# A two-layer encoder trunk: the products with seven instead of eight half blocks in both down projections, and their places in the last two output blocks

**Profile.** How to read it: one execution, slowest core, us unless ns; L and a number is a source line. 1 busy time by engine, 2 the same in 40 slices (tenths; PEclk the granted TensorE clock), 3 DMA queues, 4 the chain that set the end, 5 groups by cost and what they waited for, 6 DMA issues and landing times.

```text
span 2264.4 us, 33777 instructions
## 1 busy us (share of the span) xinstructions
PE 2254.7 (100%) x11036; PEld 1902.6 (84%) x11036; DVE 1559.0 (69%) x1892; ACT 1289.7 (57%) x1692; POOL 642.8 (28%) x1051
## 2 busy tenths in 40 slices
PE   9999999999999999999999999999999999999999
PEld 7888888988888888888888888898888888888887
DVE  6766775676767667665556678758767667678666
ACT  6655664565556555554444777556656556555444
POOL 1720001234343343412221000215344343432100
PEclk9999999999999999999999999999999999999999
DMA  8656335546676776766665555646876676778876
GB/s 277 207 197 205 134 123 177 177 152 220 217 224 210 225 218 215 223 208 201 202 204 186 186 186 169 203 140 204 250 223 214 220 222 214 221 226 237 271 225 198
DMA packets 150694, 464.70 MB, mean 205 GB/s; under 512 B 26656, under 2 KB 27552, under 8 KB 150608
## 3 DMA queue, kind: packets, MB, share of 16 engines
q1 hardware_dynamic: 121152, 423.55, 57.1%
q0 software_dynamic: 29312, 39.95, 6.5%
q10 hardware_dynamic: 144, 0.06, 0.0%
HBM read 433.17 MB, written 2.10 MB: 192 GB/s over the span
## 4 chain that ended last, share of the span: by engine, by line
PE 96%; DVE 2%; ACT 1%; issue 1%; DMA 1%; POOL 0%; SPq 0%; ACTq 0%; DVEq 0%
PE ps L475 47%; PE ps L480 23%; PE ps L433 10%; PE ps L437 5%; PE ps L418 2%; PE ps L454 2%; PE ps L1003 2%; PE ps L1005 1%; PE ps L816 1%; PE ps L1108 1%; PE ps L802 0%; DVE w_lo L407 0%; PE ps L896 0%; POOL u_t L2343 0%; DMA u_t<-z_t 0%
## 5 line engine op out<-in xcount | busy, mean ns | idle before, releaser
L379 DVE TENSOR_TENSOR w_lo<-raw,w_hi 128x1024 fp32r<-128x1024 f32 x704 | 875.8, 1247 | 585.2 <-ACT w_hi L373 582.6
L373 ACT ACTIVATE w_hi<-raw 128x1024 fp32r<-128x1024 f32 x703 | 741.6, 1059 | 719.3 <-PE ps L480 599.0
L475 PE MATMUL ps<-w_hi,xg_hl 128*128 128x512 f32 (+1 forms) x3392 | 832.1, 387 | 2.1 <-DVE xg_hl L1604 2.1
L475 PEld LDWEIGHTS ps<-w_hi,xg_hl 128*128 128x128 f32 x3392 | 631.3, 188 | 131.3 <-DVE xg_hl L1604 2.0
L480 PE MATMUL ps<-w_lo,xg_hl 128*128 128x512 f32 (+1 forms) x1696 | 449.4, 387 | 0.0
L480 PEld LDWEIGHTS ps<-w_lo,xg_hl 128*128 128x128 f32 x1696 | 316.4, 188 | 65.3 <-DVE w_lo L379 0.4
L475 PE MATMUL ps<-w_hi,a_hl 128*128 128x512 f32 x1464 | 364.5, 391 | 0.3 <-ACT kmem_tok L1240 0.2
L2343 POOL DMA_DIRECT2D u_t<-z_t x704 | 347.6, 502 | 2.8 <-issue 2.8
L475 PEld LDWEIGHTS ps<-w_hi,a_hl 128*128 128x128 f32 x1464 | 272.8, 188 | 57.5 <-issue 0.7
L480 PE MATMUL ps<-w_lo,a_hl 128*128 128x512 f32 x732 | 195.8, 389 | 0.0
L433 PE MATMUL ps<-xg_hl,w_hi 128*128 128x512 f32 x512 | 161.7, 397 | 0.0
(11 more groups left out here) (247 smaller groups left out, 2101.1 us busy)
## 6 DMA issues: line engine op xcount, KB each, us to landing
raw<-in_w_stream SPq DMA_DIRECT2D x775, 512.0 KB, 4.1
u_t<-z_t POOLq DMA_DIRECT2D x704, 34.0 KB, 3.4
t_in<-in_w_stream SPq DMA_DIRECT2D x24, 256.0 KB, 3.4
t_in<-in_w_stream POOLq DMA_DIRECT2D x24, 256.0 KB, 7.5
raw<-in_w_stream SPq DMA_DIRECT2D x14, 256.0 KB, 4.9
bias<-in_rel_bias POOLq DMA_DIRECT2D x4, 768.0 KB, 6.2
memT<-in_mem_t POOLq DMA_DIRECT2D x4, 512.0 KB, 6.2
gate_w<-in_gate_w POOLq DMA_DIRECT2D x4, 512.0 KB, 3.9
```

The source lines that it names most:

```text
L373: nc.scalar.activation(w_hi[:, s, :], raw[:, s, :], ACT.Copy).then_inc(hi_done, 1)
L379: nc.vector.tensor_tensor(w_lo[:, s, :], raw[:, s, :], w_hi[:, s, :].bitcast(F), ALU.subtract).then_inc(lo_done, 1)
L475: nc.tensor.matmul(ps[:, bank + tt, 0:n], a[:, k0 + k, tt * P:tt * P + P], w_hi[:, s, k * n:k * n + n], start=start and k == 0 and q == 0, ...
```

**Timings so far.**

| | before |
|---|---|
| time, median of 3 runs | 2266.58 us (2265.86 to 2281.33) |
| the profiled execution | 2266.04 us, span 2264.4 us |
| TensorE matmul busy | 2254.7 us (100%), 11036 matmuls |
| VectorE busy | 1559.0 us (69%) |
| ScalarE busy | 1289.7 us (57%) |
| chain that ended last | TensorE 96%, VectorE 2%, ScalarE 1%, issue 1%, DMA 1% |
| granted TensorE clock | 1.00 |
| DMA | 464.70 MB, mean 205 GB/s |

**Task.**

```python
def conv_ffn(h, w_up, conv_w, conv_b, w_down):
    u = causal_depthwise_conv(h @ w_up, conv_w, conv_b)
    val, gate = jnp.split(u, 2, axis=-1)
    return (jax.nn.gelu(gate) * val) @ w_down

x = x + conv_ffn(rms_norm(x, ffn_norm[layer]), ffn_w_up[layer], ffn_conv_w[layer],
                 ffn_conv_b[layer], ffn_w_down[layer])
```

**Change tried.** Layer 0's first two output blocks are now taken as a pair with six paired steps and 16 plain pairs. In layer 1 the first pair of blocks keeps its six steps, with another order of the plain pairs; the second has eight: one plain pair, then eight times a paired step and a plain pair, then five plain pairs. The buffers of the sums move (`t_in` of layer 0 lies where the up projection's normalized input was, `t_raw` has one buffer instead of two), and the loads of layer 0's down projection start behind a wait for the up projection. The diff, cut to its core:

```diff
-PAIRED = 6
-LAST_ORDER = [[("c", u) for u in range(6, 11)] + [x for j in range(4) for x in (("s", j), ("c", 11 + 2 * j), ("c", 12 + 2 * j))]
-              + [("s", 4), ("c", 19), ("s", 5), ("c", 20), ("c", 21)],
-              [("c", u) for u in range(6, 9)] + [x for j in range(6) for x in (("s", j), ("c", 9 + 2 * j), ("c", 10 + 2 * j))] + [("c", 21)]]
-FORMS_AT = [0, 2, 10]
+PAIR_ORDER = \
+    [[("c", u) for u in range(6, 12)] + [x for j in range(4) for x in (("s", j), ("c", 12 + 2 * j), ("c", 13 + 2 * j))]
+     + [("s", 4), ("c", 20), ("s", 5), ("c", 21)],
+     [("c", u) for u in range(6, 12)] + [x for j in range(4) for x in (("s", j), ("c", 12 + 2 * j), ("c", 13 + 2 * j))]
+     + [("s", 4), ("c", 20), ("s", 5), ("c", 21)],
+     [("c", 8)] + [x for j in range(8) for x in (("s", j), ("c", 9 + j))] + [("c", u) for u in range(17, 22)]]
+PAIRS = [sum(kind == "s" for kind, _ in order) for order in PAIR_ORDER]
+LAYER_FORMS = [PAIRS[0], max(PAIRS[1:])]
+FORMS_AT = [[0, 2, 14], [0, 2, 14, 40][:LAYER_FORMS[1] // 2]]
...
-        t_in = at("t_in", FFN + 2 * size([4, 4, RUN]), [2, UE])
-        t_raw = at("t_raw", XG + size([PAIRED, 4, 2, P]), [2, UE])
-        s_f = at("s_f", XG, [PAIRED, 4, 2, P])
-        s_hl = at("s_hl", XG, [PAIRED, 4, 2, P], R)
-        a_f = s_f[:, :, :, :, :].rearrange("p a (k t) h n -> p (a k) t h n", t=TT)
+        t_in = [at("t_in0", XG + size([PAIRS[0], 4, 2, P]), [2, UE]), at("t_in1", FFN + 2 * size([4, 4, RUN]), [2, UE])]
+        t_raw = at("t_raw", ZT, [UE])
+        s_f = [at(f"s_f{l}", XG, [LAYER_FORMS[l], 4, 2, P]) for l in range(2)]
+        s_hl = [at(f"s_hl{l}", XG, [LAYER_FORMS[l], 4, 2, P], R) for l in range(2)]
+        dn_sum = at("dn_sum", XG + size([PAIRS[0] - 1, 4, 2, P]), [COLS])
+        y_dn = at("y_dn", XG + size([PAIRS[0], 4, 2, P]), [TT, COLS])
+        a_f = [s_f[l][:, :, :, :, :].rearrange("p a (k t) h n -> p (a k) t h n", t=TT) for l in range(2)]
...
+            def down_units(l, c0, c1, steps):
+
+                for n in steps[:2]:
+                    sums_first(n, l)
+                for c in range(c0, c1):
+                    old = c - SLOTS
+
+                    sp.wait_ge(lo_done, SPLIT_OF.get(old, old + (EXTRA if l else 0)) + 1)
+                    for n in steps:
+                        if old in (RAW_OF[n], RAW_OF[n] + 1):
+                            sp.wait_ge(wsum_ready, 2 * n + 2)
+                        if c == RAW_OF[n] + 6 and n + 2 in steps:
+                            sums_first(n + 2, l)
+                    if c - 1 in RAW_OF.values():
+                        sp.dma_start(raw[:, c % SLOTS, COLS:UE], t["w_stream"][c, :, COLS:UE]).then_inc(raw_full[c % SLOTS], 16)
+                    else:
+                        unit(c % SLOTS, c)
+
+            units(4 * SLOTS, first["down0"])
+
+            sp.wait_ge(pe_unit, first["down0"])
+            rec0 = first["rec"] - EXTRA
+            down_units(0, first["down0"], rec0 + SLOTS, list(range(PAIRS[0])))
...
-            for n in range(2):
-                sums_first(n)
-            for c in range(first["down1"], N_UNITS):
-                old = c - SLOTS
-
-                sp.wait_ge(lo_done, SPLIT_OF.get(old, old) + 1)
-                for n, c0 in RAW_OF.items():
-                    if old in (c0, c0 + 1):
-                        sp.wait_ge(wsum_ready, 2 * n + 2)
-                    if c == c0 + 6 and n + 2 in RAW_OF:
-                        sums_first(n + 2)
-                if c - 1 in RAW_OF.values():
-                    sp.dma_start(raw[:, c % SLOTS, COLS:UE], t["w_stream"][c, :, COLS:UE]).then_inc(raw_full[c % SLOTS], 16)
-                else:
-                    unit(c % SLOTS, c)
...
+                if begin:
+                    if g == 2:
+                        pe.wait_ge(sum_done, 1)
+                    else:
+                        pe.wait_ge(up_out, TT * 2 * UP_ITER * (l + 1))
+                work = (((first_cols, a_part(0, 0), 4), (second_cols, a_part(1, 0), 0)),
+                        ((second_cols, s_part(3), 2),),
+                        ((first_cols, s_part(0), 5), (second_cols, s_part(2), 7)),
+                        ((first_cols, s_part(1), 6), (second_cols, a_part(1, 1), 1)))
+                for x, products in enumerate(work):
+                    pe.wait_ge(hi_done, e + x + 1)
+                    for cols, form, bank in products:
+                        product(e + x, cols, form, bank, begin and bank >= 4, False, False)
+                    pe.wait_ge(lo_done, e + x + 1)
+                    for cols, form, bank in products:
+                        done = product(e + x, cols, form, bank, False, end and bank >= 4, True)
+                    done.then_inc(pe_unit, 1)
...
+            def block_pair(g, value_there=None, freed=None):
+
+                for kind, u, e, n in GROUPS[g]:
+                    if kind == "s":
+                        paired(g, u, e, n)
+                        continue
+                    begin, end = u == PAIRS[g], u == TOK_DOWN - 1
+                    for b in range(2):
+                        if g == 2 and b and end:
+                            continue
+                        token_unit(pe, e + b, 2 * u, 2, a_hi, a_lo, 2 * b, begin, end, value_there if b == 0 else None,
+                                   (lambda tt, b=b: freed(2 * b + tt)) if freed and begin else None)
...
+                pe.wait_ge(proj_free, fblock["down0"] + 2)
+                block_pair(0, value_there)
+                for n in (2, 3):
+                    pe.wait_ge(dn_out, TT * (n - 1))
                     for u in range(TOK_DOWN):
-                        token_unit(pe, first["down0"] + TOK_DOWN * n + u, 2 * u, 2, a_hi, a_lo, 2 * (n % 2), u == 0, u == TOK_DOWN - 1,
-                                   value_there if n == 0 else None)
+                        token_unit(pe, PAIR_END + TOK_DOWN * (n - 2) + u, 2 * u, 2, a_hi, a_lo, 2 * (n % 2), u == 0, u == TOK_DOWN - 1)
...
+                if n:
+                    dve.wait_ge(lo_done, WSUM_SPLIT[n - 1, 1] + 1)
                 V.tensor_tensor(t2, t1, b22, ALU.add).then_inc(wsum_ready, 1)
                 dve.wait_ge(wsum_ready, 2 * n + 1)
                 V.tensor_tensor(t4, t2, b21, ALU.add).then_inc(wsum_ready, 1)
...
+            def pair_sums(part):
+
+                if part == 0:
+                    dve.wait_ge(p1_out, 1)
+                    ch.link(dve, V.tensor_tensor(dn_sum[:, :], y_up[:, 0, :], ps[:, 6, :], ALU.add))
+                    ch.link(dve, V.tensor_tensor(dn_sum[:, :], dn_sum[:, :], ps[:, 7, :], ALU.add))
+                if part == 1:
+                    V.tensor_tensor(y_up[:, 0, :], y_up[:, 0, :], ps[:, 0, :], ALU.add).then_inc(dn_out, 1)
+                    V.tensor_tensor(y_up[:, 1, :], dn_sum[:, :], ps[:, 1, :], ALU.add).then_inc(dn_out, 1)
+                if part == 2:
+                    V.tensor_tensor(y_dn[:, 0, :], ps[:, 2, :], dn_sum[:, :], ALU.subtract)
+                    ch.link(dve, V.tensor_tensor(y_dn[:, 1, :], ps[:, 3, :], dn_sum[:, :], ALU.subtract))
+                    ch.link(dve, V.tensor_tensor(y_dn[:, 0, :], y_dn[:, 0, :], ps[:, 7, :], ALU.add))
+                    for tt in range(TT):
+                        V.tensor_tensor(y_dn[:, tt, :], y_dn[:, tt, :], ps[:, 5, :], ALU.add).then_inc(dn_out, 1)
...
+                for e in range(first["down0"] + SLOTS, first["rec"] + SLOTS):
+                    now = e - SLOTS
+                    pos = now - first["down0"]
+                    for part, done in enumerate((WSUM_SPLIT[LAST_STEP[0], 1], PAIR_END - 2, PAIR_END - 1)):
+                        if now == done:
+                            dve.wait_ge(pe_unit, done + 1)
+                            pair_sums(part)
+                    if now in ADD_AT:
+                        x_add(ADD_AT[now])
+                    if e in SUM_BEFORE:
+                        weight_sums(SUM_BEFORE[e])
+                    if e < first["rec"]:
+                        paired_lo(dve, e)
+                    else:
+                        split_lo(dve, e)
                     if pos < 10:
                         value_slot(0, UP_ITER, pos)
-                    if u == TOK_DOWN - 1 and n < 3:
-                        down_turn(n)
-                    if n and u in (8, 9):
-                        k = 4 * (n - 1) + 2 * (u - 8)
-                        x_lo((k, k + 1))
+                    form_work(0, pos)
+                    if now in TURN_AT:
+                        down_turn(TURN_AT[now])
```

**Forecast.** The prediction took TensorE to bound the kernel and summed 2266.6 - 5.4 (matmuls saved) + 8 (emptied weight stream) + 4.5 (late product sums) + 1.5 (traffic) = 2275.2 us. It predicted 2275 us, range 2265 to 2287.

**Effect.** New time over old: 1.0104, so slower.

The changed kernel takes 2293.23 us (median of 4 runs, 2289.64 to 2293.51) against 2266.77 us for the kernel before (4 runs, 2265.86 to 2281.33). That is 26.5 us more, a ratio of 1.0104 with a 95% interval of 1.0074 to 1.0133. The profiled execution has a span of 2291.7 us, 27.3 us more than before. The prediction was 2275 us, with a range up to 2287.

What follows compares the result with a forecast made beforehand.

Steps and rivals of the forecast that it cites:

- the emptied weight stream: Start of layer 0's down projection: loads wait for the last up unit, 7 us to landing plus 1.07 us split, 8 us idle TensorE.
- the product sums behind a single plain pair: Last two output blocks: VectorE needs about 13.4 us, TensorE runs dry after 8.2 us; counted as 4.5 us idle.
- a pure gain of 4.1 us: Layer 0's share of the 5.4 us of matmul time that its paired steps take off the TensorE path.
- The saving: TensorE: 20 paired steps instead of 12, each 21 matmuls instead of 24, at 0.227 us each; 5.4 us leave the path.
- The traffic term: Alternating paired and plain steps: 2.88 MB in 10.2 us, 283 GB/s, near the full DMA rate; 1.5 us more.

**Why the prediction was wrong, and where it was right.**

**The main cause.** The kernel got 26.5 us slower because TensorE, the bound of the whole program, came to a stop at three places where an operation it needs is issued too late: for 8.6 us at the start of layer 0's down projection, for 8.1 us at layer 0's first paired step, and for 5.7 us (behind 1.5 us for tile adds) at the first paired step of the last two blocks. Each stop was followed by matmuls at half clock, so that each place cost 10.2 to 10.4 us of matmul time. With only those three orders changed (the weight units of layer 0's down projection loaded ahead, GpSimd's accumulating loads issued before its wait, three plain pairs instead of one in front of the last paired steps), and all 20 paired steps kept, the kernel took 2266.1 us instead of 2293.2, the time of the kernel before (2266.16).

**The direction and two of the three stops were forecast.** The sum had 8 us for the emptied weight stream at layer 0's down projection; the stop was 8.58 us. It had 4.5 us for the product sums behind a single plain pair; its own figures, 13.4 us of work on VectorE against 8.2 us for TensorE, give 5.2, and the stop was 5.72 us, with 1.52 us for tile adds just before it that the sum did not have. With the raw units loaded ahead the kernel took 2280.3 us, with three plain pairs in front of the last blocks' paired steps 2283.1 us: 12.9 and 10.1 us back.

**The step that failed: a stop was left out of the sum.** This is the step by which the prediction missed most. It took layer 0's paired steps as a pure gain of 4.1 us and asked only when the sync queue may load. It did not ask where, in GpSimd's fixed order, the accumulating loads stand: behind a load that waits for the last value tile. That wait ended at 1009, TensorE came to the first paired step at 1010.4, the accumulated sum was there at 1016.8. This cost 8.1 us of stop and 10.4 us with the half clock. With these loads issued before that wait, and nothing else changed, the stop fell to 2.1 us and the kernel took 2286.9 us. What is left of it comes with weight units that land late beside the moved loads (8.0 to 9.9 us after their issue instead of 3.2 to 3.4), and it is gone when the weight units are loaded ahead too. The sum had 14 us of loss (8, 4.5 and 1.5); the places measured make 32.4 us (31.0 and 1.4), and 10.4 of the 18.4 us between them are this stop.

The Trainium skill, page "DMA: Bandwidth & Descriptors", section "Anatomy of one DMA — SWDGE (gpsimd) path", says that DMA engines do not wait on semaphores, and that a wait happens on the issuing sequencer before dispatch. The trace agrees: GpSimd waited 12.62 us for VectorE before it issued the `fconv` load at 1009.38, and the accumulating loads followed at 1009.95.

**The second omission: the clock.** The sum counted idle time alone. Matmuls that start every 0.227 us at full clock start every 0.43 us behind each stop (at 2175.67, 2176.10 and 2176.52 behind the third), and the windows of 20 us around the three stops show a granted clock of 0.83, 0.91 to 0.92 and 0.84. That is the lower of the two levels, 1.2 instead of 2.4 GHz, for part of each window. Taking the stops from the missing matmul time leaves 10.2 - 8.6 = 1.6, 10.4 - 8.1 = 2.3 and 10.4 - 5.7 - 1.5 = 3.2 us, 7.1 us in sum; a few tenths of that are shorter gaps and the counting of whole matmuls. The kernel before has no such stop in these windows and a clock of 1.00. The Trainium skill, page "TensorE: Matmul & The Clock Gate", section "Part 1: The HAM clock gate", names the same two levels and says that idleness throttles the array and activity releases it; the trace agrees, with those clocks behind the three stops.

**The saving was right.** 24 matmuls fewer, 5.4 us. With 31.0 us at the three places and 1.4 us for one late weight sum that makes 31.0 + 1.4 - 5.4 = 27.0 us, against 27.3 us between the spans.

**The traffic term.** The prediction gave 1.5 us to the alternation of paired and plain steps near the full DMA rate. In the changed kernel one late sum cost 1.44 us of waiting: it stood behind an accumulating load that landed 8.4 us after its issue (2220.05 to 2228.50), in a window with a DMA share of 0.94. With the three orders mended the alternating eight proved the dearer choice: eight alternating paired steps took 2266.1 us (2262.08 to 2267.58), six with two plain pairs behind each 2260.9 us (2260.18 to 2263.2), at DMA shares of 0.93 to 0.95 against 0.84 to 0.86 in the same 40 us (2180 to 2220). That the high share is the reason was not shown. Eight steps also give VectorE a fourth block of activation sums, and the order and the number of steps were not changed apart. The profiled execution of the alternating kernel is one of its fastest, with a span only 1.9 us above that with six, and what its slower ones wait for stays open.

**What the change was worth.** The idea of paired steps in layer 0 was good. With its loads in time and the old order in the last two blocks the kernel took 2260.9 us, 5.9 us less than the kernel before beside it (ratio 0.9976, 0.9966 to 0.9986), where the 18 matmuls saved are worth 4.1 us; two waits of 0.7 and 0.3 us that the kernel before has at 2058 to 2060 us are gone too.

**What to carry to other kernels.**

When work is added in a new place, write down for every engine what its program does just before it, the engines that only issue transfers included: here an unchanged wait in GpSimd's program, behind which the new loads were put, cost as much as either of the two waits that one could foresee from the diff. Here stops of some 6 to 9 us in a saturated TensorE cost 1.6 to 3.2 us more than their length, mostly by the half clock behind them. And a stream that is kept full ahead of time should not be emptied for the sake of a buffer that is needed 12 units later; put the wait in front of the first load that needs the buffer.

**What the runs showed that I had not expected.**

With the accumulating loads alone moved ahead, the raw units issued beside them landed after 8.0 to 9.9 us, where the same units in the changed kernel, without such loads beside them, landed after 3.2 to 3.4 us. The mended order made a new, shorter wait, and it took the weight stream loaded ahead to hide it. Cutting the first stop from 8.58 to 4.47 us by order of issue alone moved the median by only 1.3 us, within the spread of the runs. And for accumulating loads, 256 KB landed after 6.9 us in the median, against 3.7 us for a plain load of the same size.
